# One mixer layer's VectorE order: short products, a gate's norm and its reciprocal between the taps of a long convolution

## The diff under test

Nothing that is computed changes, and no operation is added to or taken from DVE, PE or POOL. The order in the mixers does.

On DVE, the short products (q = 10 and 11) stand ahead of tap 7, the mean subtraction of the norm of B_V ahead of tap 10, and its reciprocal and scaling ahead of tap 18. The copy of transposed v stands directly behind the taps. The mean subtraction of C and A's gate stand behind A's convolution. On PE, the sums of C leave the products: the first stands behind the transposes of v, the second behind the spatial mix. The group sums no longer wait for D (`gD`), but for `mix_read`, and use PSUM pairs 0 and 1 alone. On ACT the rounding of the four output units stands ahead of C's squares, and the Silu of C stands in the loop over groups. The groups' order is A, B, D, C. C's squares go to another tile (`lnc_square`).

```diff
+        lnc_square = cut(big, HOME[C_G] * T, 2, T)
-        GO = [0, 2, 3, 1]
+        GO = [0, 1, 3, 2]
...
 PE, behind product 11 and behind product 13
                         channel_sum(2, [proj[:, HOME[B_V] + ct, :] for ct in range(2)]).then_inc(s["lnb_sum"], 1)
-                        pe.wait_ge(*step(l, "lnc_in", 1))
-                        channel_sum(3, [outs[:, 4 + ct, :] for ct in range(2)]).then_inc(s["lnc_sum"], 1)
                     if q == 13:
...
-                        pe.wait_ge(*step(l, "lnc_sq", 2))
-                        channel_sum(3, [proj[:, HOME[A_H] + ct, :] for ct in range(2)]).then_inc(s["lnc_var"], 1)
...
 PE, behind product 15
                 pe.wait_ge(*step(l, "vn_ready", 2))
-                pe.wait_ge(*step(l, "lnc_root", 1))
+                pe.wait_ge(*step(l, "lnb_root", 1))
...
                 tr.then_inc(s["vt_tr"], 1)
+                pe.wait_ge(*step(l, "lnc_in", 1))
+                channel_sum(3, [outs[:, 4 + ct, :] for ct in range(2)]).then_inc(s["lnc_sum"], 1)
...
                 mm.then_inc(s["mix_done"], 1)
+                pe.wait_ge(*step(l, "lnc_sq", 2))
+                channel_sum(3, [lnc_square[:, ct, :] for ct in range(2)]).then_inc(s["lnc_var"], 1)
                 pe.wait_ge(*step(l, "pooled", 1))
+                pe.wait_ge(*step(l, "lnc_root", 1))
...
-                pe.wait_ge(*step(l, "gD", 2))
+                pe.wait_ge(*step(l, "mix_read", 1))
                 for i, g in enumerate(GO):
                     pe.wait_ge(*step(l, "g_sq", 2 * i + 2))
-                    if i == 2:
-                        pe.wait_ge(*step(l, "mix_read", 1))
-                    channel_sum((i + 2) % 4, [hT[:, 2 * g + ct, :] for ct in range(2)]).then_inc(s["g_sum"], 1)
-                pe.wait_ge(*step(l, "g_root", 2))
+                    if i >= 2:
+                        pe.wait_ge(*step(l, "g_root", i - 1))
+                    channel_sum(i % 2, [hT[:, 2 * g + ct, :] for ct in range(2)]).then_inc(s["g_sum"], 1)
+                pe.wait_ge(*step(l, "gD", 2))
...
 ACT, behind the squares of B_V's norm
-                for ct in range(2):
-                    act.wait_ge(*step(l, "lnc_xc", ct + 1))
-                    act.activation(proj[:, HOME[A_H] + ct, :], outs[:, 4 + ct, :], ACT.Square).then_inc(s["lnc_sq"], 1)
                 for q in (12, 13):
                     evac(q, proj[:, HOME[B_U] + q - 12, :])
                 act.wait_ge(*step(l, "lnb_var", 1))
                 root(2, stat[:], W, s["lnb_root"])
+                for q in (14, 15):
+                    evac(q, proj[:, HOME[A_B] + q - 14, :])
+                for q in range(12, 16):
+                    upper(u4 + q)
+                for ct in range(2):
+                    act.wait_ge(*step(l, "lnc_xc", ct + 1))
+                    act.activation(lnc_square[:, ct, :], outs[:, 4 + ct, :], ACT.Square).then_inc(s["lnc_sq"], 1)
                 act.wait_ge(*step(l, "lnc_var", 1))
                 root(3, stat2[:], W, s["lnc_root"])
-                for q in (14, 15):
-                    evac(q, proj[:, HOME[A_B] + q - 14, :])
-                for ct in range(2):
-                    act.wait_ge(*step(l, "lnc_hat", ct + 1))
-                    act.activation(outs[:, 4 + ct, :], outs[:, 4 + ct, :], ACT.Silu, bias=v_("ln_c_b", l, ct),
-                                   scale=v_("ln_c_g", l, ct)).then_inc(s["gC"], 1)
-                for q in range(12, 16):
-                    upper(u4 + q)
...
                         g = GO[i]
+                        for ct in range(2) if g == 2 else ():
+                            act.wait_ge(*step(l, "lnc_hat", ct + 1))
+                            act.activation(outs[:, 4 + ct, :], outs[:, 4 + ct, :], ACT.Silu, bias=v_("ln_c_b", l, ct),
+                                           scale=v_("ln_c_g", l, ct)).then_inc(s["gC"], 1)
...
 DVE, inside the loop over the taps
                 for k in range(TAPS_C):
+                    if k == 7:
+                        for q in (10, 11):
+                            dve.wait_ge(*step(l, "pj_done", q + 1))
+                            dve.wait_ge(*step(l, f"pj_free{q % 2}", 5))
+                            dve.tensor_tensor(two(zin[:, q - 10, 2:2 + T]), pp(q % 2), two(proj[:, HOME[A_H] + q - 10, :]),
+                                              ALU.mult).then_inc(s[f"pj_free{q % 2}"], 1)
+                    if k == 10:
+                        dve.wait_ge(*step(l, "lnb_sum", 1))
+                        (two subtractions of the mean from B_V) .then_inc(s["vxc"], 1)
+                    if k == 18:
+                        dve.wait_ge(*step(l, "lnb_root", 1))
+                        link(dve.reciprocal(stat[:], stat[:]))
+                        (scaling of B_V, two tiles) .then_inc(s["vn_ready"], 1)
                     for ct in range(2):
...
 DVE, behind the taps, in the new order
+                copy of transposed v (vt_copy), A's convolution (unchanged),
+                subtraction of C's mean (lnc_xc), A's gate (gA), D's pooling (unchanged),
+                reciprocal and scaling of C (lnc_hat), additions of B, B's gate (gB), D's scale (gD)
```

More of the change, by code:

```diff
@@ L861, in _ @@
                         channel_sum(2, [proj[:, HOME[C_G] + ct, :] for ct in range(2)]).then_inc(s["lnb_var"], 1)
-                        pe.wait_ge(*step(l, "lnc_sq", 2))
-                        channel_sum(3, [proj[:, HOME[A_H] + ct, :] for ct in range(2)]).then_inc(s["lnc_var"], 1)
                 pe.wait_ge(*step(l, "vn_ready", 2))
-                pe.wait_ge(*step(l, "lnc_root", 1))
+                pe.wait_ge(*step(l, "lnb_root", 1))
                 for n in range(4):
                     for ct in range(2):
-                        tr = pe.transpose(PP[3][:, n // 2, (n % 2) * W + ct * P:(n % 2) * W + ct * P + P],
+                        tr = pe.transpose(PP[2][:, n // 2, (n % 2) * W + ct * P:(n % 2) * W + ct * P + P],
                                           proj[:, HOME[B_V] + ct, n * P:(n + 1) * P], ident[:])
                 tr.then_inc(s["vt_tr"], 1)
+                pe.wait_ge(*step(l, "lnc_in", 1))
+                channel_sum(3, [outs[:, 4 + ct, :] for ct in range(2)]).then_inc(s["lnc_sum"], 1)
                 pe.wait_ge(*step(l, "vt_copy", 1))
@@ L1263, in _ @@
                             act.wait_ge(*step(l, "merged", 2 * (i - 2)))
-                        root((i + 1) % 4, (stat, stat2)[(i - 1) % 2][:], W, s["g_root"])
+                        root((i - 1) % 2, (stat, stat2)[(i - 1) % 2][:], W, s["g_root"])
                     if i >= 2:
@@ L1492, in _ @@
                 for k in range(TAPS_C):
+                    if k == 7:
[6 more added lines that the diff above has]
+                        dve.wait_ge(*step(l, "lnb_sum", 1))
+                        for ct in range(2):
+                            dve.scalar_tensor_tensor(two(proj[:, HOME[B_V] + ct, :]), pp(2), -1.0 / W, two(proj[:, HOME[B_V] + ct, :]), ALU.mult,
+                                                     ALU.add).then_inc(s["vxc"], 1)
+                    if k == 18:
+                        dve.wait_ge(*step(l, "lnb_root", 1))
+                        link(dve.reciprocal(stat[:], stat[:]))
+                        for ct in range(2):
+                            v = proj[:, HOME[B_V] + ct, :]
+                            link(dve.tensor_tensor(v, v, stat[:], ALU.mult))
+                            dve.tensor_scalar(v, v, v_("ln_v_g", l, ct), v_("ln_v_b", l, ct), ALU.mult, ALU.add).then_inc(s["vn_ready"], 1)
                     for ct in range(2):
@@ L1507, in _ @@
                 last.then_inc(s["lnc_in"], 1)
[L1509 to L1520, removed]
+                dve.wait_ge(*step(l, "vt_tr", 1))
+                dve.tensor_copy(vtok.rearrange("p (h a) w -> p h (a w)", h=2), PP[2][:]).then_inc(s["vt_copy"], 1)
                 dve.wait_ge(*step(l, "pj_free0", 6))
@@ L1533, in _ @@
                     link(dve.tensor_reduce(outs[:, ct, SEQ:T], tapC[:, :, 0:TAPS_A], AX.X, ALU.add))
+                dve.wait_ge(*step(l, "lnc_sum", 1))
+                for ct in range(2):
+                    dve.scalar_tensor_tensor(two(outs[:, 4 + ct, :]), pp(3), -1.0 / W, two(outs[:, 4 + ct, :]), ALU.mult,
+                                             ALU.add).then_inc(s["lnc_xc"], 1)
+                dve.wait_ge(*step(l, "pj_free0", 8))
+                dve.wait_ge(*step(l, "pj_free1", 8))
+                for ct in range(2):
+                    dve.tensor_tensor(outs[:, ct, :], outs[:, ct, :], proj[:, HOME[A_B] + ct, :], ALU.mult).then_inc(s["gA"], 1)
                 for ct in range(2):
@@ L1548, in _ @@
                 dve.tensor_tensor(outs[:, 6:8, 0:POOL], head16[:], pin[:, :, 15:15 + POOL], ALU.subtract).then_inc(s["pooled"], 1)
[L1550 to L1555, removed]
                 dve.wait_ge(*step(l, "lnc_root", 1))
@@ L1561, in _ @@
                     dve.tensor_tensor(o, o, stat2[:], ALU.mult).then_inc(s["lnc_hat"], 1)
```

## The program it belongs to

```
a_b, a_c, a_h, b_u, b_v, c_a, c_g, d_p = split(h @ w_in, 8)
out_a = a_b * dwconv3(a_c * a_h)                              # A
out_b = b_u * chunk_spatial_mix(layernorm(b_v))               # B
glu   = c_a * sigmoid(c_g)
out_c = silu(layernorm(dwconv31(glu) + conv_c_b))             # C
out_d = (poolings of d_p, minus d_p) @ pool_w * pool_scale    # D
merged = concat(rmsnorm(out_a), rmsnorm(out_b), rmsnorm(out_c), rmsnorm(out_d))
x = x + gate1 * (merged @ w_out)
```

## Baseline

| what | value |
| --- | --- |
| median of 3 runs | 1727.39 us (1726.95 to 1729.53) |
| the profiled execution, its own time | 1730.72 us |
| its span, first to last instruction | 1728.9 us |
| PE busy | 1493.9 us (86%) |
| DVE busy | 600.8 us (35%) |
| ACT busy | 460.9 us (27%) |
| POOL busy | 397.8 us (23%) |
| mixer part of layer 0, first tap to the end of its group norms | about 217 to 358 us |
| mixer part of layer 1, the same stretch | about 845 to 986 us |

### One profiled run, no edit

One profiled execution on the slowest core, in us unless ns is written; L12 is line 12 of the kernel. 1 busy time (PEld: TensorE's weight loads), 2 busy tenths in 40 slices (PEclk: granted clock), 3 DMA queues, 4 the chain that ended last, 5 costly groups with the idle time before them and its releaser, 6 DMA issues.

```text
span 1728.9 us, 26020 instructions
## 1 busy us (share of the span) xinstructions
PE 1493.9 (86%) x11320; PEld 1429.8 (83%) x11320; DVE 600.8 (35%) x815; ACT 460.9 (27%) x646; POOL 397.8 (23%) x288
## 2 busy tenths in 40 slices
PE   5777794797999999998967784999999997999992
PEld 4555694697999999997967682999999997999992
DVE  6657598634102111014697623111110110010115
ACT  6767421433222122222313413111111110010114
POOL 1101571253344333443460512000000000000005
PEclk9999897899999999998988896999999998999995
DMA  9999230113423323233221017589788694649644
GB/s 319 327 307 348 70 98 27 47 55 122 126 74 90 118 74 98 59 101 98 74 73 49 6 55 288 180 272 333 257 287 299 237 325 134 215 146 304 228 146 166
DMA packets 249970, 286.64 MB, mean 166 GB/s; under 512 B 7470, under 2 KB 241600, under 8 KB 249815
## 3 DMA queue, kind: packets, MB, share of 16 engines
q1 hardware_dynamic: 244886, 272.17, 48.5%
q0 software_dynamic: 3760, 12.09, 1.9%
q10 hardware_dynamic: 1200, 0.56, 0.1%
HBM read 266.45 MB, written 19.07 MB: 165 GB/s over the span
## 4 chain that ended last, share of the span: by engine, by line
PE 71%; DVE 15%; DMA 5%; issue 3%; SPq 2%; ACT 2%; POOL 1%; POOLq 0%; DVEq 0%; ACTq 0%
PE PP L746 29%; PE PP L1014 22%; PE PP L1026 11%; DVE work L1500 7%; DMA mem<-in_w_ada 4%; PE PP L759 2%; PE PP L791 2%; DVE stat L1596 2%; PE PP L720 1%; PE PP L731 1%; PE PP L985 1%; PE PP L996 1%; DVE stat L1429 1%; DVE mem L1442 1%; DVE mem_r L1438 1%
## 5 line engine op out<-in xcount | busy, mean ns | idle before, releaser
L746 PE MATMUL PP<-hT_r,mem_r 128*128 128x260 f32 x2624 | 428.6, 284 | 4.6 <-DVE xT L1454 3.2
L1014 PE MATMUL PP<-big,mem 128*128 128x144 f32 (+2 forms) x2816 | 377.3, 297 | 15.6 <-issue 14.8
L1014 PEld LDWEIGHTS PP<-big,mem 128*128 128x128 f32 x2816 | 374.9, 192 | 16.7 <-issue 15.4
L604 POOL TENSOR_TENSOR mem_r<-mem,mem_r 128x1024 fp32r<-128x1024 f32 (+1 forms) x108 | 278.9, 2596 | 407.9 <-ACT mem_r L1142 407.2
L746 PEld LDWEIGHTS PP<-hT_r,mem_r 128*128 128x128 f32 x2624 | 362.5, 189 | 6.5 <-issue 2.5
L746 PE MATMUL PP<-mem_r 128*128 128x260 f32 x1312 | 263.8, 283 | 0.0
L746 PEld LDWEIGHTS PP<-mem_r 128*128 128x128 f32 x1312 | 201.7, 188 | 0.0
L1026 PE MATMUL PP<-big,mem 128*128 128x144 f32 (+2 forms) x1408 | 193.5, 294 | 0.0
L1026 PEld LDWEIGHTS PP<-big,mem 128*128 128x128 f32 x1408 | 186.6, 190 | 0.0
L1690 DVE TENSOR_TENSOR big<-PP,stat 128x256 f32<-128x256 f32 x88 | 37.4, 425 | 391.8 <-ACT stat L1325 391.8
L702 POOL DMA_INDIRECT mem<-y_by_expert,place x10 | 10.1, 1009 | 621.6 <-SPq L534 618.8
(11 more groups left out here) (236 smaller groups left out, 1097.0 us busy)
## 6 DMA issues: line engine op xcount, KB each, us to landing
mem<-in_w_moe SPq DMA_DIRECT2D x48, 1536.0 KB, 8.7
mem<-in_w_ada SPq DMA_DIRECT2D x48, 1024.0 KB, 11.0
mem<-in_w_moe SPq DMA_DIRECT2D x32, 1408.0 KB, 9.0
mem<-in_w_dense SPq DMA_DIRECT2D x20, 1024.0 KB, 5.4
mem<-in_w_in SPq DMA_DIRECT2D x16, 1024.0 KB, 5.4
mem<-in_w_moe SPq DMA_DIRECT2D x16, 1024.0 KB, 6.7
mem<-in_w_dense SPq DMA_DIRECT2D x16, 704.0 KB, 4.8
mem<-in_w_out SPq DMA_DIRECT2D x8, 1024.0 KB, 5.1
```

Of the source, the lines that this page charges most:

```text
L604: pool.tensor_tensor(r_(raw), raw, read_(hi), ALU.subtract).then_inc(w_lo, 1)
L746: mm = pe.matmul(PP[q][:, h, 0:HT], r_(w[:, k, :]), r_(x[:, k, HT * h:HT * h + HT]), start=(i == 0 and w is wh and x is hi), stop=(i == le ...
L1014: mm = pe.matmul(PP[w][:, f % 2, 0:n], raw[:, w, k, :], hn[:, k, 0:n], start=(k == 0), stop=(k == KD - 1))
```

## Measured

Run time stayed within half a per cent, up by 0.29%.

The changed kernel takes **1732.71 us** (median of 7 runs, 1730.94 to 1735.01). The kernel before, run between them, took 1726.95 us (7 runs, 1725.84 to 1731.01). The ratio is 1.0029 with a 95% interval of 1.0017 to 1.0040, so the change costs 5.8 us by the medians and 2.9 to 6.9 us by the interval. The forecast was 1736.5, a cost of 9.1. The direction and the range were right, and the cost was put 3.3 us too high. The profiled execution took 1733.08 us with a span of 1731.3.

A forecast was written before the change was run, and what follows sets the result against it. PE held 71% of the chain and DVE 15%, with DVE the engine to follow; idle (+12.7), holds (-10.6) and later group-norm waits came to +4.5 us a layer, so 1727.4 + 9.1 = 1736.5 us, range 1730 to 1743.

The forecast's parts named there:

- The wait at tap 7: DVE inside the taps: 28.9 us idle a layer waiting for products 10 and 11, while 17.1 us of POOL's holds vanish.
- The norm of B_V inside the taps: DVE, behind tap 17: reciprocal needs no wait, starts at 281.0, ends with scaling at 286.8; the earlier 4.44 us idle is gone.
- They hold four tap instructions: 4 x 2.15 = 8.6 us: POOL's four `lower` for the output units, 290.7 to about 301.5, each hold one of taps 20 to 25: 8.6 us.
- C's second square is done at 323.05 ..., its sum at full clock takes 1.9: PE's second sum of C: 1.9 us, root done at 325.7, before DVE's pooling ends at 326.7.
- mix at half clock: Slower rival: PE's clock rises later, the mix takes 3.3 us more, C's root passes the pooling by 2.8; 1742, chance 0.05.
- the four units don't hold the taps: Faster rival: POOL's four `lower` miss the taps, 8.6 us a layer off, deciding from 4.5 on; 1719, chance 0.08.
- The Silu in the third turn: ACT's group loop: Silu of C with two table loads brings D's root at 350.95, 2.05 us after DVE is ready.
- The rival with a drain at each switch of tables: Slower rival in ACT's group turns: each table switch adds 1.38 us, +6.4 us a layer; 1740, chance 0.03.
- The sum: Whole kernel: +4.5 us a layer, +9.1 us in all, giving 1736.5 us, 0.5% slower.

The follow-up runs named there:

- Run 1: Changed kernel with short products moved to ahead of tap 17, B_V's mean ahead of tap 18, its reciprocal ahead of tap 26: 1707.19 us, ratio 0.9885.
- Run 2: Kernel before with only the short products moved ahead of tap 7: 1756.26 us, ratio 1.0163.
- run 8: Changed kernel with ACT rounding only the first output unit ahead of C's squares, the other three behind C's root: 1732.48 us, one run.
- run 9: As run 8, plus three ACT copies of 128 columns, read by nothing, directly behind the one rounding: 1730.93 us, one run.
- run 4: Changed kernel with ACT's rounding of the four output units behind C's root instead of ahead of C's squares: 1730.36 us, ratio 1.0012.
- Run 3: Changed kernel with the Silu of C moved ahead of ACT's loop over the groups: 1728.38 us, ratio 1.0005.

## Afterwards

### Why the prediction was right, and where it was off

**The wait at tap 7: right.** Its length (29.0 for 28.9), its releaser, its two parts and the holds that DVE escapes through it (17.4 for 17.1) came out as worked out. The forecast's own rows give 17.4 too: 263.17 - 232.56 - 13.2. Run 1 shows that it decides the sign. Run 2 shows the same from the other side.

**The norm of B_V inside the taps: right.** The reciprocal follows tap 17 without a wait. It ran at 280.7, for 281.0 forecast.

**"They hold four tap instructions: 4 x 2.15 = 8.6 us": the term that was mis-sized.** None of these taps was held. POOL's first operation waited 13.7 us (16.08 less the 2.4 that it needs), and the four holds fell behind the taps on shorter instructions and cost 6.1. That is 2.5 us a layer less. The price of one hold in the taps was right, as run 8 shows. What was wrong was to carry over from the earlier trace rows that every POOL operation beside a tap holds it. At every `lower` of those rows ACT stood idle when POOL began, and I had not looked at that. I looked at when POOL would run, not at which of the two would have to wait. By the Trainium skill, page "SBUF — State Buffer", section "SBUF: two separate sides", a VectorE instruction with two SBUF inputs and a GpSimd one that reads SBUF share an exclusive port pair, and whichever starts first blocks the other for its whole length. The rows agree that it is one or the other. They show besides that the loser can stay out for 24 tap instructions in a row, and runs 8 and 9 that for `lower` in this place ACT's work tips it.

**"C's second square is done at 323.05 ..., its sum at full clock takes 1.9": also off, the other way.** The sum took 3.60 at a granted clock of 0.55, 1.7 more. The pooling had been meant to cover it and covered half: DVE idles 0.82 ahead of C's reciprocal. The kernel before had a warning that the earlier trace rows doesn't give: behind an idle place of 3.49 us on PE, its group sum at 343.94 took 3.71. In run 4, where PE stood idle for only 0.54 us, C's second sum took 2.02. Both terms together give -2.5 + 0.8 = -1.7, and the first group reciprocal came 2.0 earlier than forecast (337.32 for 339.3).

**The rival "mix at half clock": did not happen.** The mix ran at a granted 0.91 and took 4.01 us for 16 matmuls. But its idea, that PE's clock falls in the gaps that the change opens, did hold one step later, at C's second sum.

**The rival "the four units don't hold the taps": half right.** They don't. But they hold what stands behind, and 2.5 of the 8.6 saved is less than the 4.5 from which it would have decided.

**The Silu in the third turn: right.** The idle time was 1.82 for 2.05. The rival with a drain at each switch of tables fails on ACT's own rows: the load ends at 342.88 + 1.28 = 344.16 and the Silu starts at 344.17; the load back ends at 348.05 and the root starts at 348.07. Nor is there a pause ahead of a load. The page "ScalarE: Activation LUTs" of the Trainium skill, section "What ACT_TABLE_LOAD costs", has 1.38 us of drain beside the load; the 1.28 of the load agrees, and no row here shows the drain. Run 3 shows what the Silu with its two loads costs in this place: 4.3 us over two layers by the medians.

**The sum.** Per layer 2.8 and 3.3 us for 4.5, in all 6.1 for 9.1. The runs' medians give 5.8.

**What stays open.** Why ACT's work tips the choice between POOL's `lower` and DVE is not shown, nor why the pooling sum at 239.97 got in with ACT at work, nor why POOL stayed out long after ACT had stopped (in run 9 ACT stopped 0.5 us behind POOL's asking). The order of groups A, B, D, C and the new places of C's sums on PE were not tried by themselves.

### What to carry to other kernels

A wait that is put into an in-order loop belongs where its producer will be done, and the loop's own rate there has to be read with its holds in it (42.94 us for 32 instructions, not 21.1): moved from tap 7 to tap 17, with the norm behind it, the same block saves 12.9 us a layer. Where two engines block each other, ask not only which operations meet but which of the two will wait; here the answer changed with what a third engine did, and only a run could tell. Moving the work to where the other engine has short instructions makes the hold cheaper, but doesn't remove it. A function that switches the activation table is better placed in idle time of ACT than inside a chain that goes from group to group.

### What the runs showed of the hardware that was not expected

- A POOL operation on SBUF that needs about 2.4 us alone stood for 16.08 us while DVE ran instructions with two SBUF inputs back to back, and slowed none of them (0.66 us each).
- With ACT idle at the moment at which POOL asks, the same operation takes 2.50 us and one tap instruction is held by about 2.1; with three ACT copies of 0.7 us in all at that moment, it takes 16.07 and none is held (one run each, both layers alike). A pooling sum that asked with ACT at work got in all the same, at 239.97 in the kernel before.
- Behind a table load of 1.28 us the next activation starts within 0.02 us.
- A pause of 3.77 us on PE, behind a mix at a granted 0.91, was followed by a sum at a granted 0.55, which took 3.60 us in place of 1.92.
